# A SiLU table outside attention, shorter VectorE steps, staged first loads and alternating search rounds in a fused decoder layer

**Trace summary.** One profiled execution on the slowest core, in us unless ns is written; L12 is line 12 of the kernel. 1 busy time (PEld: TensorE's weight loads), 2 busy tenths in 40 slices (PEclk: granted clock), 3 DMA queues, 4 the chain that ended last, 5 costly groups with the idle time before them and its releaser, 6 DMA issues.

```text
span 1889.8 us, 25974 instructions; the slowest of 8 cores (1878.7 to 1889.8 us)
## 1 busy us (share of the span) xinstructions
PE 1575.2 (83%) x7128; PEld 657.9 (35%) x7128; DVE 1137.3 (60%) x1786; ACT 932.7 (49%) x1736; POOL 543.4 (29%) x698
## 2 busy tenths in 40 slices
PE   3699788898899786876998899878977988678798
PEld 1244333343333333322343334323323333213343
DVE  1432578557766666686768666886656777432331
ACT  1211344554566655546677674456476777632110
POOL 3313424333322334423223332322223210003211
PEclk9899999989999898888999999898998999859899
DMA  6899657793769646446876577355783565708397
GB/s 150 132 140 174 133 89 110 137 187 68 123 120 155 103 83 132 76 82 119 165 126 111 99 140 140 60 91 105 143 162 60 95 110 97 162 9 136 61 152 155
DMA packets 63354, 221.69 MB, mean 117 GB/s; under 512 B 7152, under 2 KB 7408, under 8 KB 63216
## 3 DMA queue, kind: packets, MB, share of 16 engines
q0 software_dynamic: 53712, 186.34, 60.1%
q1 hardware_dynamic: 9504, 33.70, 5.3%
HBM read 389.55 MB, written 16.78 MB: 215 GB/s over the span
## 4 chain that ended last, share of the span: by engine, by line
PE 48%; DVE 20%; ACT 12%; issue 10%; DMA 5%; POOL 4%; DVEq 1%; ACTq 0%; SPq 0%; POOLq 0%
PE pp L539 10%; PE pp L523 10%; PE pp L511 10%; ACT maskb L837 4%; PE pp L680 4%; DVE sc L1094 3%; PE pp L592 2%; DVE rcp L1157 2%; PE pp L697 2%; DMA fw<-ffn_down 2%; DMA xs<-x 2%; PE pp L660 2%; DVE maskb L1124 2%; ACT R L828 2%; PE pp L670 2%
## 5 line engine op out<-in xcount | busy, mean ns | idle before, releaser
L523 PE MATMUL pp<-hT,fw 128*128 128x512 bf16 x1408 | 363.1, 397 | 75.8 <-DVE th L952 75.5
L511 PE MATMUL pp<-hT,fw 128*128 128x512 bf16 x1408 | 364.3, 398 | 30.8 <-DVE gT L959 15.6
L539 PE MATMUL pp<-gT,fw 128*128 128x512 bf16 x1408 | 336.4, 391 | 17.8 <-DVE gT L959 10.1
L828 ACT ACTIVATE R<-pp,wabs 128x512 f32<-128x512 f32 (+3 forms) x320 | 186.9, 620 | 180.4 <-DVE sc L1094 81.6
L1094 DVE SCALAR_TENSOR_TENSOR sc<-R,wsgn,sc 128x512 f32<-128x512 f32 (+3 forms) x280 | 217.3, 776 | 73.2 <-ACT R L828 54.7
L837 ACT ACTIVATE maskb<-sc,sm 128x384 bf16<-128x384 f32 (+13 forms) x154 | 201.0, 1305 | 45.9 <-DVE sm L1130 44.0
L1210 POOL DMA_DIRECT2D fw<-ffn_up x176 | 98.0, 557 | 434.2 <-PE pp L523 392.3
L523 PEld LDWEIGHTS pp<-hT,fw 128*128 128x128 bf16 x1408 | 135.0, 101 | 252.0 <-issue 120.7
L749 ACT ACTIVATE th<-pp 128x512 f32<-128x512 f32 x176 | 104.4, 594 | 239.2 <-PE pp L511 238.7
L952 DVE SCALAR_TENSOR_TENSOR th<-th,pp 128x512 f32<-128x512 f32 x176 | 120.4, 684 | 148.5 <-ACT th L749 147.9
L511 PEld LDWEIGHTS pp<-hT,fw 128*128 128x128 bf16 x1408 | 136.3, 101 | 208.8 <-issue 73.1
(11 more groups left out here) (166 smaller groups left out, 2002.0 us busy)
## 6 DMA issues: line engine op xcount, KB each, us to landing
fw<-ffn_up POOLq DMA_DIRECT2D x176, 512.0 KB, 6.6
fw<-ffn_down POOLq DMA_DIRECT2D x88, 512.0 KB, 7.0
mw<-mix_w POOLq DMA_DIRECT2D x64, 384.0 KB, 6.3
mw<-mix_w POOLq DMA_DIRECT2D x40, 512.0 KB, 7.2
xs<-x SPq DMA_DIRECT2D x32, 512.0 KB, 9.4
x<-xs SPq DMA_DIRECT2D x16, 512.0 KB, 8.8
out<-xs SPq DMA_DIRECT2D x16, 512.0 KB, 5.5
mw<-mix_w POOLq DMA_DIRECT2D x4, 400.0 KB, 6.3
```

The source lines that it names most:

```text
L511: mm = e.matmul(bank(b), lhsT=wv[:, c, :], rhs=hT[:, c, :], start=c == 0, stop=c == 7)
L523: mm = e.matmul(bank(b), lhsT=wv[:, c, :], rhs=hT[:, c, :], start=c == 0, stop=c == 7)
L539: mm = e.matmul(bank(b), lhsT=fslot[i % FW_SLOTS][:, q % 16 * 128:q % 16 * 128 + 128], rhs=gT[:, f, :], start=f == 0, stop=f == 21)
L828: e.activation(out=Rr[hp][:, 0:n], in_=bank(b, n), func=AF.Relu, scale=wabs[:, t, 2 * j + hp:2 * j + hp + 1]).then_inc(a_s, 1)
```

**Timings so far.**

| what | value |
|---|---|
| time, median of 3 runs | 1890.95 us (1888.54 to 1900.74) |
| time of the profiled execution | 1891.32 us |
| span of its slowest core | 1889.8 us (cores 1878.7 to 1889.8) |
| PE busy | 1575.2 us, 83% |
| DVE busy | 1137.3 us, 60% |
| ACT busy | 932.7 us, 49% |
| POOL busy | 543.4 us, 29% |
| granted TensorE clock, share of full | 0.925 on this core |
| chain that ended last, by engine | PE 48%, DVE 20%, ACT 12%, issue 10%, DMA 5% |
| Tanh of the feed-forward (L749, ACT) | 104.4 us, 176 of 594 ns |
| counting passes of the search on ACT (L837) | 201.0 us in 154 instructions of the group |
| counting passes of the search on DVE (L1124) | 103.1 us, 70 of 1473 ns |
| longest single wait of the w3 matmuls (L523) for DVE | 11.4 us |

**Computes.**

```python
def swiglu(h, w1, w3, w2):
    return (jax.nn.silu(h @ w1) * (h @ w3)) @ w2

# indexer and attention, for a block of 128 queries
dots = jnp.einsum('bqhd,bsd->bqhs', qib, ki)                       # 8 indexer heads
score = jnp.einsum('bqhs,bqh->bqs', jax.nn.relu(dots), wib) * idx_scale
score = jnp.where(causal[None], score, -jnp.inf)
_, sel = lax.top_k(score, topk)                                    # topk = 256
# softmax attention of 8 query heads over the selected keys (one shared k, v head)

# the layer: SEQ 2048, D_MODEL 1024, D_FF 2816
x = x + 0.5 * swiglu(rms_norm(x, ffn1_norm), ffn1_w1, ffn1_w3, ffn1_w2)
h = rms_norm(x, mix_norm)
q, k, v, qi, ki, wi, u, g_attn, g_pool = jnp.split(h @ w_in, SPLIT_POINTS, axis=-1)
# q, k normed per head; rope on q, k, qi, ki
y_attn = dsa_attention(q, k, v, qi, ki, wi, topk)
y_pool = multiscale_pool(u, pool_w, pool_b, pool_scale)
merged = sigmoid(g_attn) * (y_attn @ proj_attn) + sigmoid(g_pool) * (y_pool @ proj_pool)
x = x + merged @ w_out
x = x + 0.5 * swiglu(rms_norm(x, ffn2_norm), ffn2_w1, ffn2_w3, ffn2_w2)
```

**Change tried.** Six things change. (1) A feed-forward step uses the Silu function of ScalarE, one instruction on ScalarE and one on VectorE, when the planner holds the table to be loaded: it goes to the table with Exp at an attention step, and back to the table with Silu when none has come for 6 us. The other steps keep Tanh. (2) The score unit of head 0 is read by VectorE straight from PSUM, as max(x, 0) times w, without ScalarE, and the relu results go through three buffers where there were two. (3) Search rounds alternate, eight on ScalarE and eight on VectorE. (4) The rope table, the normalization, the rope of k, the bracket of the search and the end of a tile's attention are cut into shorter plan steps, so that other VectorE work can stand between their parts. (5) At the front the second weight load waits for three quarters of the first token block, and the second token block waits for the eighth feed-forward step. (6) The v operand holds one copy of v between blocks of ones that are set once. The planner makes a new order from all of it.

```diff
-COUNT_ON_ACT = [it % 3 != 2 for it in range(NIT)]
+COUNT_ON_ACT = [it % 2 == 0 for it in range(NIT)]
...
                     if f == 0:
-                        need += [("ft", fb, half)]
-                    if half == 0 and n:
-                        need += [("u3", n - 1, 0)]
-                    parts = [("pe", 4 * MM)] + ([("act", 0.6), ("dve", 0.72)] if half else [])
+                        need += [("ft", fb, j) for j in range(4 * half, 4 * half + 4)]
+                    if half == 0 and n >= 2:
+                        need += [("u3", n - 2, 1)]
+                    parts = [("pe", 4 * MM)] + ([("silu", 0.6)] if half else [])
                     yield need, ("u1", n, half), parts, None
                 for half in range(2):
                     parts = [("pe", 4 * MM)] + ([("dve", 0.72)] if half else [])
-                    yield [], ("u3", n, half), parts, None
+                    yield ([("u1", n - 1, 1)] if n and half == 0 else []), ("u3", n, half), parts, None
                 i = 33 * fb + f + FW_SLOTS
                 if i < 264:
                     yield load_fw(i)
...
-        yield [("u3", 4, 1)], ("tab",), [("dve", 16.0), ("act", 3.0)], None
+        for i in range(21):
+            yield [("u3", 3 + i // 2, 1)], ("tab", i), [("dve", 0.8)], None
+        yield [], ("tab", 21), [("act", 3.8)], None
...
+    table, since = "silu", 0.0
+    silu = {}
...
+        if what[0] == "qk":
+            if table != "exp":
+                free["act"] += 1.3
+            table, since = "exp", now
+        if parts and parts[-1][0] == "silu":
+
+            if table == "exp" and now - since > 6.0:
+                table = "silu"
+                free["act"] += 1.3
+            silu[what[1]] = table == "silu"
+            parts = parts[:-1] + [("act", 0.6)] + ([] if table == "silu" else [("dve", 0.72)])
         when = at
         for i, (eng, cost) in enumerate(parts):
...
+        S_FUSED = [j == 0 for t, j, s0, n in UNITS]
+        RELUS, RELU_OF = [], []
+        for no in range(len(UNITS)):
+            RELUS.append(2 * no - sum(S_FUSED[:no + 1]))
+            RELU_OF += [(no, hp) for hp in range(2) if hp or not S_FUSED[no]]
...
-                    busy[b0] = (a_s, 2 * no + 1)
-                    busy[b1] = (a_s, 2 * no + 2)
+                    busy[b0] = (v_s, 2 * no + 1) if S_FUSED[no] else (a_s, RELUS[no] + 1)
+                    busy[b1] = (a_s, RELUS[no] + 2)
...
-                    e.activation(out=th[n % 2], in_=bank(b), func=AF.Tanh, scale=0.5).then_inc(a_th, 1)
+                    if SILU[n]:
+                        e.activation(out=th[n % 2], in_=bank(b), func=AF.Silu).then_inc(a_th, 1)
+                    else:
+                        e.activation(out=th[n % 2], in_=bank(b), func=AF.Tanh, scale=0.5).then_inc(a_th, 1)
...
-                        if no >= 1:
-                            e.wait_ge(v_s, 2 * no - 1 + hp)
-                        e.activation(out=Rr[hp][:, 0:n], in_=bank(b, n), func=AF.Relu, scale=wabs[:, t, 2 * j + hp:2 * j + hp + 1]).then_inc(a_s, 1)
+                        if S_FUSED[no] and hp == 0:
+                            continue
+                        r = RELUS[no] + hp
+                        if r >= 3:
+                            old, ohp = RELU_OF[r - 3]
+                            e.wait_ge(v_s, 2 * old + ohp + 1)
...
+                elif kind == "u1" and step[2] == 1 and not SILU[step[1]]:
                     n = step[1]
                     e.wait_ge(a_th, n + 1)
                     e.scalar_tensor_tensor(out=th[n % 2], in0=th[n % 2], scalar=1.0, in1=bank((52 * (n // 22) + 2 * (n % 22)) % 3), op0=ALU.add, op1=ALU.mult).then_inc(v_u, 1)
                 elif kind == "u3" and step[2] == 1:
                     n = step[1]
                     e.wait_ge(p_h3, n + 1)
-                    e.wait_ge(v_u, n + 1)
                     if n % 22 == 0 and n:
                         e.wait_ge(p_acc, 8 * (n // 22))
-                    e.tensor_tensor(out=gT[:, n % 22, :], in0=th[n % 2], in1=bank((52 * (n // 22) + 2 * (n % 22) + 1) % 3), op=ALU.mult).then_inc(v_g, 1)
+                    u3 = bank((52 * (n // 22) + 2 * (n % 22) + 1) % 3)
+                    if SILU[n]:
+                        e.wait_ge(a_th, n + 1)
+                        e.scalar_tensor_tensor(out=gT[:, n % 22, :], in0=th[n % 2], scalar=2.0, in1=u3, op0=ALU.mult, op1=ALU.mult).then_inc(v_g, 1)
+                    else:
+                        e.wait_ge(v_u, n + 1 - sum(SILU[m] for m in range(n)))
+                        e.tensor_tensor(out=gT[:, n % 22, :], in0=th[n % 2], in1=u3, op=ALU.mult).then_inc(v_g, 1)
                 elif kind == "d" and step[3] == 5:
                     fb, dj = step[1:3]
...
-                    no = step[1]
+                    no, b0, b1 = step[1:]
                     t, j, s0, n = UNITS[no]
                     scv = sc[t % 2][:, s0:s0 + n]
                     for hp in range(2):
                         h = 2 * j + hp
-                        e.wait_ge(a_s, 2 * no + 1 + hp)
+                        R = Rr[(RELUS[no] + hp) % 3][:, 0:n]
                         if h == 0:
-                            if s0 == 0 and t >= 2:
+                            e.wait_ge(p_s, no + 1)
+                            if t >= 2:
                                 e.wait_ge(v_mk, t - 1)
-                            e.tensor_scalar(out=scv, in0=Rr[hp][:, 0:n], scalar1=wsgn[:, t, 0:1], scalar2=None, op0=ALU.mult).then_inc(v_s, 1)
+                            e.tensor_scalar(out=scv, in0=bank(b0, n), scalar1=0.0, scalar2=w0[:, t:t + 1], op0=ALU.max, op1=ALU.mult).then_inc(v_s, 1)
                         else:
+                            e.wait_ge(a_s, RELUS[no] + 1 + hp)
                             e.wait_ge(v_s, 2 * no + 1 if hp else 2 * UNIT_OF[t, j - 1, s0] + 2)
-                            e.scalar_tensor_tensor(out=scv, in0=Rr[hp][:, 0:n], scalar=wsgn[:, t, h:h + 1], in1=scv, op0=ALU.mult, op1=ALU.add).then_inc(v_s, 1)
+                            e.scalar_tensor_tensor(out=scv, in0=R, scalar=wsgn[:, t, h:h + 1], in1=scv, op0=ALU.mult, op1=ALU.add).then_inc(v_s, 1)
                 elif kind == "br":
-                    t = step[1]
+                    t, part = step[1:]
...
+                    if i == 1:
+                        e.wait_ge(d_x[2], 16)
...
                     ch = step[1]
-                    if ch >= 2:
+                    if ch == 1:
+                        e.wait_ge(v_g, 8)
+                    else:
                         e.wait_ge(d_x1, 64 if ch == 2 else 192)
```

More of the change, by code:

```diff
@@ L127, in ffn_norm @@
             yield [("fr", fb)], ("fb", fb), [("pe", 1.5), ("act", 0.62)], ((1, RING), 1)
-            for half in range(2):
+            for j in range(8):
                 need = [("fb", fb)] + ([("u3", 22 * fb - 1, 1)] if fb else [])
-                yield need, ("ft", fb, half), [("dve", 2.9)], None
+                yield need, ("ft", fb, j), [("dve", 0.73)], None
     def mix_in():
-        yield [("u3", 4, 1)], ("tab",), [("dve", 16.0), ("act", 3.0)], None
+        for i in range(21):
+            yield [("u3", 3 + i // 2, 1)], ("tab", i), [("dve", 0.8)], None
+        yield [], ("tab", 21), [("act", 3.8)], None
         yield [], ("xl", 1), [], None
@@ L142, in mix_in @@
             yield [("mr", c)], ("mb", c), [("pe", 1.5), ("act", 0.62)], ((1, RING), 1)
-            for half in range(2):
+            for j in range(8):
                 need = [("mb", c)] + ([("wo", c - 2, 7)] if c >= 2 else [])
-                yield need, ("mt", c, half), [("dve", 2.9)], None
+                yield need, ("mt", c, j), [("dve", 0.73)], None
             if c in (0, 2):
@@ L209, in search @@
             span = (t + 1) * 128
-            yield [("tile", t)], ("br", t), [("dve", span * 0.0021 + 1.4 if t >= 2 else 0.2)], None
+            yield [("tile", t)], ("br", t, 0), [("dve", span * 0.00105 + 0.5 if t >= 2 else 0.2)], None
+            if t >= 2:
+                yield [], ("br", t, 1), [("dve", span * 0.00105 + 1.0)], None
             turned = [("mx", t - 1, len(mask_units(t - 1)) - 1)] if t else []
@@ L321, in make_plan @@
         th[1] = next(th[0], None)
-    return order, free, done
-PLAN, PLAN_END, PLAN_DONE = make_plan()
+    return order, free, done, silu
+PLAN, PLAN_END, PLAN_DONE, SILU = make_plan()
 def build_nc():
@@ L370, in build_nc @@
         Eb = keep("E", 2048, BF16)
-        Rr = [keep("R%d" % i, 512, F32) for i in range(2)]
+        Rr = [keep("R%d" % i, 512, F32) for i in range(3)]
         scr = keep("scr", 3072, F32)
@@ L513, in tensor @@
                         mm.then_inc(p_h1, 1)
-                        busy[b] = (v_u, n + 1)
+                        busy[b] = (a_th, n + 1) if SILU[n] else (v_u, n + 1 - sum(SILU[m] for m in range(n)))
                 elif kind == "u3":
@@ L669, in tensor @@
                     for hp in range(2):
```

(91 more changed lines are left out.)

155 lines of the change are left out of this document (72 added, 83 removed).

**Outcome.** New time over old: 1.026, so slower.

| | before | after |
|---|---|---|
| time | 1889.74 us, median of 4 | 1970.95 us, median of 4; undisturbed runs 1935.86 and 1944.10 |
| ratio of the undisturbed runs | 1 | 1.026, interval 1.0212 to 1.0307 |
| profiled execution: time, span | 1891.32, 1889.8 us | 1935.86, 1934.3 us |
| PE busy, and the rest of the span | 1575.2, 314.6 us | 1576.8, 357.5 us |
| DVE busy | 1137.3 us | 1137.4 us |

Two of the four runs after had one die at a lower clock and took about 2000 us; every ratio here leaves such runs out, while a median is over all runs of a kernel.

The account below looks back on a forecast made before the run. TensorE was busy for 83% of the span with its matmuls unchanged, so gains had to come from its 315 us idle. The terms 10 + 30 + 4 + 10 - 6 = 48 us gave 1843 us, range 1797 to 1880 us.

Parts of the forecast that it names:

- the attention stage: Score units, search and attention of each tile: better flow there was to give 10 us, before 6 us for table loads.
- the relu passes that leave ScalarE: Score units: 80 of 320 relu passes were to leave ScalarE, about 50 us of its work, helping the score units.
- The w3 matmuls would get back 30 of 64 us of waiting for VectorE: Feed-forward: Silu frees the PSUM bank after ScalarE alone; half of the other 64 us of waits, 30 us, gained.
- less 6 us for table loads: Attention stage: table loads landing on a critical exponential were to cost 6 us.
- The loads feared at the gates of the merge: Merge gates or twice every tile: a hundred unforeseen loads at 1.3 us, about 1973 us; slower by over 1%: 0.07.
- Up to 120 us of work leave VectorE: Feed-forward on Silu: up to 120 us of work were to leave VectorE, which every chain uses.
- The rope table, 10 us: Front: cutting up the rope table's VectorE steps lets the feed-forward through, some 10 us of an 11.4 us wait.
- The first token block, 4 us: Front: less traffic beside the first token block was to take 4 us off the chain's 16.11 us wait.
- Alternating rounds, about nothing: Search: three rounds in 16 move, worth 1 us a tile in a chain partly on the path, with more hand-overs.
- The 3.07 and 3.40 us of a round: Search near the end: a round costs 3.07 us on VectorE and 3.40 us on ScalarE, start to start.

**Why the prediction was wrong.**

The prediction was 1843 us, range 1797 to 1880, with a chance of 0.07 for slower; the change took 1936 and 1944 us, 2.6% more than before (1.026, interval 1.0212 to 1.0307). The step that failed is the attention stage. The prediction gave it a gain of 10 us, since the relu passes that leave ScalarE were to help the score units; reading head 0 on VectorE cost 30 us instead. A second part was not in the sum at all: the planner's new order, 20 us. Both were shown by taking them away, each to about 10 us either way.

**The main cause: VectorE now holds the PSUM bank of head 0.** The prediction counted the relu passes that leave ScalarE as a help, from their busy time, and put them at 80 where 40 left (320 became 280). But ScalarE was half idle (busy for 49% of the span), and those passes had a second task: they freed the bank, and could do so up to two relu results ahead of VectorE. Now the bank waits until VectorE, in its fixed order, has done the brackets and rope steps that stand ahead. TensorE's idle time ahead of score units grew from 28.7 to 85.3 us, 49.8 us of it ended by that VectorE instruction; in one case TensorE stood 7.47 us while ScalarE was idle. With head 0 put back through ScalarE and every other step in its place, the kernel took 1909.57 us, a ratio of 1.010 instead of 1.026: 30 us, on TensorE's order unchanged. The gain lies where the waits lay: tile 13's mask came at 1424 us instead of 1453. On the second order tried, the same edit was worth 40 us (1.0153 to 0.9941).

**The second cause: the order.** The prediction took the order for given and summed local waits. The change makes the planner lay out everything anew, and its own end went from 1680 to 1722. That end depends on small things: with the planner's assumed duration of a matmul at 0.2185 in place of 0.22, the changed kernel in another order took 1921.19 us, a ratio of 1.0153; the kernel before, with 0.2205, took 1906.22 us, a ratio of 1.0079 against itself. So of the measured 2.6%, about 1.1 points went away with another order of the change, and the one other order of the kernel before that was run is 0.8% longer than its own. The order shows in one place above all: the masks of tiles 13 and 14 are 164 us apart after the change and were 117 us apart before, with 575 matmuls between them instead of 472, and with head 0 back on ScalarE in the same order they are still 166 us apart. From the end of the last tile's attention on these three take about 200 us.

With both causes removed the kernel took 1877.48 us, a ratio of 0.9941 (0.9922 to 0.996). So they account for all of the slowdown. Apart they were 1.6 and 1.1 points, together 3.2; that the sum is larger is not clear of the noise. Part of it was luck: the default order of the kernel before is, by the planner's own end, the shortest of nine near it, and that of the change the longest of nine. With neither default order, 1.0153 against 1.0079, the change is slower by 0.7%. Even with both causes removed the kernel is 11 us faster than before, not 48.

The terms of the sum, one by one:

- *The w3 matmuls would get back 30 of 64 us of waiting for VectorE, less 6 us for table loads.* The wait did vanish, 75.5 to 0 us for VectorE and 3.3 us for ScalarE. With all steps put back to Tanh on the same order it came back to 21.0 us only, so most of it had gone with the new order and conditions. The same run says what Silu with its 42 table loads was worth to the time: 19 us (1.0363 against 1.026), where these two terms make 24. That is within the noise, so this part of the sum held. There are 21 loads for Exp and 21 for Silu of 1283 ns, 54 us of ScalarE; alone they were not measured. The loads feared at the gates of the merge, the prediction's strongest way to a slower kernel, did not come: their Tanh ran after Silu and after Exp with no load of its own.
- *Up to 120 us of work leave VectorE.* 129 steps gave up one instruction of 684 ns, 88 us, but VectorE was as busy after as before (1137.4 and 1137.3 us). The three search rounds a tile that moved to it brought as much: with the old split of rounds back it was busy for 83.6 us less. So the relief on which the prediction counted for every chain was not there.
- *The rope table, 10 us.* Its 11.4 us wait is gone, and at 74 us the kernel was about three feed-forward steps ahead (159 of their matmuls against 114). But TensorE then waited 11.3 us for a weight load that took 20.85 us to land, and the down projection of the first block ended at 181.9 us against 178.2 before. The gain was given back. Two things stood in the DMA engines' way that had not stood there before: the second token block, now issued at 69 us instead of 4, and ahead of that weight load in GpSimd's queue five loads of mixing weights, issued at 93 to 96 us, which follow the rope table's last step in the plan. Before, they were issued at 55 to 58 us, just ahead of TensorE's wait for the rope table. Which of the two cost the 11.3 us was not run.
- *The first token block, 4 us.* Its third quarter landed at 14.4 us and the last by 15 us, when the DMA engines fell idle; before, the last came at 19.5. GpSimd, however, issues the weight loads from the same queue as its additions of squares, and stood in it for 11.6 us until three quarters of the token block had landed: its seven additions then ran in one piece up to 26.2 us, where before they ended at 23.1. TensorE started its norm matmuls after 26.4 us of waiting where it had 23.3. This cost 3 us. The staging alone was not run.
- *Alternating rounds, about nothing.* With two rounds of three back on ScalarE in the same order, the kernel took 1967.62 us, 27 us more. That is the largest help measured in the change, and the prediction had dismissed it; since the order was laid out for alternation, part of the 27 us may be the misfit of the older split to it. The 3.07 and 3.40 us of a round on VectorE and ScalarE, read at the end where both are free, said nothing of rounds that wait for a place on a busy engine.

What stays open is how much the finer steps of VectorE and the planner's new conditions for the feed-forward are worth; they cannot be told from the order that they cause.

Chain of waits after, 95 to 150 us, the longest pieces around that load (start us, us, what):

```profile
95.12 1.74 PE pp L553 x8
...
97.39 20.85 DMA fw<-ffn_up
...
118.48 3.49 PE pp L541 x8
```

The loads of mixing weights in GpSimd's timeline, before and then after:

```profile
54.87 0.54 POOL L1217 DMA_DIRECT2D poolw<-pool_w  x1
55.39 2.13 POOL L1233 DMA_DIRECT2D mw<-mix_w  x4
```

```profile
92.87 0.54 POOL L1270 DMA_DIRECT2D poolw<-pool_w  x1
93.39 2.13 POOL L1286 DMA_DIRECT2D mw<-mix_w  x4
97.39 0.53 POOL L1263 DMA_DIRECT2D fw<-ffn_up  x1 [1.87 <-PE pp L553]
```

And the chain after in the first 40 us:

```profile
2.91 11.45 DMA xs<-x
...
24.98 1.26 POOL nacc L1292
...
38.28 1.86 PE pp L541 x4
```

The row at 38.28 us is the second group of four of TensorE's feed-forward matmuls; before, the same group was at 35.16 us. The first four ran at 35.63 and at 32.51 us.

**What to carry to other kernels.**

Before fusing a pass away, ask which buffer it frees and on which engine. Here a half-idle ScalarE that copied out of PSUM kept TensorE apart from a VectorE whose fixed order held other work, and removing 40 passes of 620 ns cost 30 us. Where a planner makes one static order, any change also draws a new order; run the old and the new kernel with a few neighbouring constants before a difference of 1% or 2% is put down to the edit. A wait that a local edit removes is worth its time only if nothing in the order behind it takes the same time back.

**What the runs showed of the hardware.**

A switch between Silu and Exp cost ScalarE 1283 ns and at most 0.1 us more: in the timeline of ScalarE in the kernel with the other order and head 0 through ScalarE (start us, us, engine, line) the loads begin 0.02 us after the activation before them ends, and the next activation starts 0.01 us behind the load.

```profile
1266.59 0.47 ACT L865 ACTIVATE R<-pp,wabs 128x256 f32<-128x256 f32 x1 [5.13 <-DVE sc L1138]
1267.08 1.28 ACT L780 ACT_TABLE_LOAD   x1
1268.37 0.60 ACT L780 ACTIVATE th<-pp 128x512 f32<-128x512 f32 x1
1268.99 1.28 ACT L892 ACT_TABLE_LOAD   x1
1270.28 0.60 ACT L892 ACTIVATE E<-pp 128x512 bf16<-128x512 f32 x1
1270.78 0.59 ACT L893 ACTIVATE E<-pp 128x512 bf16<-128x512 f32 x1
```

The last two rows overlap by 0.1 us, as activations do here with no load between them; a load takes that overlap away.

The Trainium skill, page "ScalarE: Activation LUTs", section "What ACT_TABLE_LOAD costs", gives the same 1283 ns, and adds a drain of about 1380 ns to every switch. No such drain is in these rows; the measurement decides, and the 42 loads of the changed kernel take 54 us of ScalarE, not twice that.

The granted clock moved with the waits. Its mean on the slowest core was 0.921 of the full 2.4 GHz after the change and 0.937 with both causes removed, each a mix of stretches at 2.4 and at 1.2 GHz. After the 11.3 us wait for the weight load the granted clock was 0.54 from 118.5 to 122 us, and eight feed-forward matmuls took 3.49 us that took 1.74 us at full clock at 95 us. TensorE's busy time for the same 7128 matmuls fell from 1576.8 to 1560.3 us. So of the 57.7 us between these two spans (1934.3 and 1876.6 us), 41.2 us are idle time that went away and 16.5 us are the same matmuls in less busy time.
